# Four experts of a mixture layer: five of 22 hidden tiles with the rows stationary, and some whole 128-column products in the down projection

## The chip, the cores and the metric

One core of one Trainium2 chip runs the whole forward pass of a small network in one launch. The metric is the device time of that launch in microseconds (us). Everything is in fp32.

## The reference, cut to what matters

Four layers act on 256 tokens of width 1024. The change is in the feed-forward part of the second layer, a mixture of eight experts with the two best experts for each token:

```python
def moe_swiglu(u, router_w, w1, w3, w2):          # u: 256 tokens x 1024
    logits = (tokens @ router_w).astype(F32)
    top_vals, top_idx = lax.top_k(logits, TOP_K)  # TOP_K = 2
    gates = jax.nn.softmax(top_vals, axis=-1)
    ...
    def run_block(args):
        tok_idx, e = args
        xb = tokens[tok_idx]
        return (jax.nn.silu(xb @ w1[e]) * (xb @ w3[e])) @ w2[e]   # 1024 -> 2816 -> 1024
    ...
    out = jnp.zeros((N, D), y.dtype).at[slot_tok].add(y * slot_g)
```

## The kernel before

All weights of the program come through one stream of 1 MB chunks, in the order in which they are used. SyncE issues one DMA for a chunk into a ring of nine slots (`sb_ring`) once TensorE has finished with the chunk that was there nine places before. An expert takes 33 chunks: 22 hold one hidden tile each (128 of the 2816 hidden features, its columns of w1 and of w3), 11 hold w2.

Experts are sorted by how many tokens chose them, and each has room for a fixed number of rows n: 98, 88, 80, 72 and four times 64 (one of these is expert 0, which comes first). They run in the order 64, 98, 64, 88, 80, 64, 72, 64, and their places in this order are e = 0 to 7. So e = 1, 3, 4 and 6 are the **larger experts** (98, 88, 80, 72 rows), and only they are touched. The 64-row experts run with other code (`few_rows`, L1794), in which the rows are already stationary.

A larger expert has two phases.

- **Hidden phase**, `hidden_tile` (L1704), for m = 0 to 21. The weights are the stationary operand, in two halves of 64 columns (`sides`: columns 0 to 63 and 64 to 127), each with its own half of TensorE's columns; the gathered rows `UCT` (128 features x n) move. A tile has 2 (w1, w3) x 8 (kt) x 2 (sides) = 32 products. ScalarE then takes the Silu of the w1 part (L1934), VectorE multiplies with the w3 part (`hidden_out`, L2047) into `H[:, m]`. Tile m uses PSUM bank m % 4.
- **Down phase**, `down` (L1715), for o = 0 to 7: 22 products over m for each side, again with 64 columns of w2 stationary and `H[:, m, 0:n]` moving, into one PSUM bank. After `down(e, o)` come the transpose of the previous output tile (`turn`, L1835) and, from o = 2 on, its placing back to the 256 tokens with a one-hot matrix (`place`, L1843).

In the hidden phase the last placing of the expert before (`place_last`) stands behind tile 0 and two transposes of the gates (`spread_gates`) behind tile 4. The order on each engine is that of the written code; semaphores alone couple the engines. An fp32 product appears in the trace as two weight loads and two matmul records, so a hidden tile has 64 records of each, and a `down` has 88.

Of the kernel before, what the change touches and what calls it, by code (L numbers as in the profile page):

```python
# [16 lines left out]
ALU = mybir.AluOpType  # L17
ACT = mybir.ActivationFunctionType
AX = mybir.AxisListType.X

P = 128
D = 1024
KT = D // P
T = 256
# [3 lines left out]
FT = FF // P  # L28
NE = 8
BLOCKS = 16  # L30
# [14 lines left out]
PLACES = [(0, HALF)] + [(1 + r, RANK_CAPS[r]) for r in RANK_ORDER]  # L45
FEW = [n == HALF for _c, n in PLACES]
# [15 lines left out]
EXPERT_CH = FFN_CH  # L62
# [8 lines left out]
PRE_CH = MOD_CH + IN0_CH + OUT_CH + FFN_CH + MOD_CH + LAYERS * ADA_CH + PW1_CH + OUT_CH  # L71
STREAM_CH = PRE_CH + NE * EXPERT_CH + LAYERS * L2_CH
HOMES = (6144, 10752, 13104, 15968)

# [215 lines left out]
def build(nc, a):  # L292

    ctx = ExitStack()
    with ctx:
# [24 lines left out]
        PS = ctx.enter_context(nc.psum_tensor("PS", [P, 8, 512], F32))  # L320
# [18 lines left out]
        ones, ident = const("ones"), const("ident")  # L339
# [6 lines left out]
        ws = Stream(nc, ring, a["stream"], landed, [area(at, CH) for at in HOMES], home_landed, PRE_CH - OUT_CH + RING)  # L346
# [927 lines left out]
        done = {}  # L1274
# [207 lines left out]
        for m in range(KT):  # L1482
# [9 lines left out]
            stop = TAPS_BEFORE_GATE[m + 1] if m + 1 < KT else len(order)  # L1492
# [52 lines left out]
        H = area(0, FT * T).rearrange("p (k t) -> p k t", k=FT)  # L1545
        EX = area(FT * T, 2 * T).rearrange("p (b t) -> p b t", b=2)
        UTM = UC.rearrange("p k (t c) -> p t k c", t=2)
        UCT = area(8192, KT * CAP).rearrange("p (k c) -> p k c", k=KT)
        S1 = area(9216, 2 * CAP).rearrange("p (t c) -> p t c", t=2)
        SG = area(9472, 2 * P).rearrange("p (t c) -> p t c", t=2)  # L1550
        HQ = area(15712, 2 * P).rearrange("p (b c) -> p b c", b=2)
# [101 lines left out]
        with Stage(nc, "experts", ["s1_built", "sg_built", "left_done", "right_done", "silu_ready", "hidden", "sg_turned", "pl_copied",  # L1653
# [9 lines left out]
            sides = ((0, left_done, y_left, gathered_left), (64, right_done, y_right, gathered_right))  # L1663
            chunks_at = [sum(FT if FEW[i] else COUNTED for i in range(e)) for e in range(NE + 1)]
            turns_at = [KT * sum(not FEW[i] for i in range(e)) for e in range(NE + 1)]
            pairs_at = [FT // 2 * sum(FEW[:e]) for e in range(NE + 1)]

            def over_capacity(eng):
                return eng.value_load(full_flag[0:1, 0:1], min_val=0, max_val=1)
# [33 lines left out]
            def _(pe):  # L1703
                def hidden_tile(e, m, src, n):  # L1704

                    w = ws.chunk(first + e * EXPERT_CH + m).rearrange("p (n k c) -> p n k c", n=2, k=KT)
                    for h in range(2):
                        for kt in range(KT):
                            for c, side_done, _y, _g in sides:
                                ins = pe.matmul(PS[c:c + 64, m % 4, h * T:h * T + n], w[:, h, kt, c:c + 64], src[:, kt, 0:n],  # L1710
                                                start=(kt == 0), stop=(kt == KT - 1))
                                if h == 1 and kt == KT - 1:
                                    ins.then_inc(side_done, 1)

                def down(e, o, n):  # L1715

                    for m in range(FT):
                        b = o * FT + m
                        g = first + e * EXPERT_CH + FT + b // BLOCKS
                        if b % BLOCKS == 0 or m == 0:  # L1720
                            ws.wait(pe, g)
                        if o == 0 and m >= FT - 3:
                            pe.wait_ge(hidden, e * FT + m + 1)
                        w = ws.chunk(g)[:, (b % BLOCKS) * P:(b % BLOCKS + 1) * P]
                        for c, side_done, y_done, _g in sides:
                            ins = pe.matmul(PS[c:c + 64, 4 + o % 2, 0:n], w[:, c:c + 64], H[:, m, 0:n],  # L1726
                                            start=(m == 0), stop=(m == FT - 1))
                            if m == FT - 1:
                                ins.then_inc(y_done, 1)
                            elif b % BLOCKS == BLOCKS - 1 and not FEW[e]:  # L1730
                                ins.then_inc(side_done, 1)
# [121 lines left out]
                def within_capacity():  # L1853

                    pe.wait_ge(s1_built, 2)
                    gather(0, 0)
                    gather(0, 1)
                    for e in range(NE):
                        pe.wait_ge(u_copied, 2 * e + 2)
                        if FEW[e]:  # L1860
                            few_rows(e)
                            continue
                        for m in range(FT):
                            ws.wait(pe, first + e * EXPERT_CH + m)
                            if m >= 4:
                                pe.wait_ge(hidden, e * FT + m - 3)
                            elif e and m < 2:
                                pe.wait_ge(yc_copied, e * KT - 1 + m)
                            elif e:
                                pe.wait_ge(y_added, e * KT - 3 + m)  # L1870
                            hidden_tile(e, m, UCT, PLACES[e][1])
                            if m == 0 and e:
                                place_last(e - 1)
                            if m == 4:
                                spread_gates(e)
                        for o in range(KT):
                            if o >= 2:
                                pe.wait_ge(y_copied, turns_at[e] + o - 1)
                            else:
                                pe.wait_ge(hidden, e * FT + FT - 3)  # L1880
                            down(e, o, PLACES[e][1])
                            if o >= 1:
                                turn(e, o - 1)
                            if o >= 2:
                                place(e, o - 2)
                            if o == KT - 2 and e + 1 < NE:
                                pe.wait_ge(s1_built, 2 * e + 4)
                                gather(e + 1, 0)
                        if e + 1 < NE:
                            pe.wait_ge(pl_copied, e + 1)  # L1890
                            gather(e + 1, 1)
                        turn(e, KT - 1)
                        place(e, KT - 2)
                    place_last(NE - 1)
# [29 lines left out]
            def _(act):  # L1924
                def silus(e, n):

                    if e:
                        act.wait_ge(hidden, e * FT)
                    for m in range(FT):
                        act.wait_ge(left_done, chunks_at[e] + m + 1)  # L1930
                        act.wait_ge(right_done, chunks_at[e] + m + 1)
                        if m >= 2:
                            act.wait_ge(hidden, e * FT + m - 1)
                        nc.scalar.activation(EX[:, m % 2, 0:n], PS[:, m % 4, 0:n], ACT.Silu).then_inc(silu_ready, 1)  # L1934
                        if n < T and m == 5:
                            copy_gates(e, n)

# [76 lines left out]
            def _(dve):  # L2014
# [29 lines left out]
                def hidden_out(e, m, n):  # L2044

                    dve.wait_ge(silu_ready, e * FT + m + 1)
                    dve.tensor_tensor(H[:, m, 0:n], PS[:, m % 4, T:T + n], EX[:, m % 2, 0:n], ALU.mult).then_inc(hidden, 1)  # L2047

                def add_placed(e, o):

                    dve.wait_ge(placed, e * KT + o + 1)
                    dve.tensor_tensor(YT[:, o, :], YT[:, o, :], PS[:, 2 + o % 2, 0:T], ALU.add).then_inc(y_added, 1)
# [41 lines left out]
                def within_capacity():  # L2094

                    one_hot(0, S1, 0, s1_built)
                    one_hot(0, SG, 2, sg_built)
                    rank_tables()
                    for e in range(NE):
                        if FEW[e]:  # L2100
                            few_rows(e)
                            continue
                        for m in range(FT):
                            if e and m == 1:
                                add_last(e - 1)
                                dve.wait_ge(sg_turned, e)
                                one_hot(e, SG, 2, sg_built)
                            if m == 6 and e + 1 < NE:
                                next_rows(e)
                            hidden_out(e, m, PLACES[e][1])  # L2110
                        for o in range(KT):
                            dve.wait_ge(turned, turns_at[e] + o + 1)
                            if e * KT + o >= 2:
                                dve.wait_ge(placed, e * KT + o - 1)
                            n = PLACES[e][1]
                            dve.tensor_copy(YC[0:n, o % 2, :], PS[0:n, o % 2, 0:P]).then_inc(yc_copied, 1)
                            if 1 <= o < KT - 1:
                                add_placed(e, o - 1)
                        add_placed(e, KT - 2)
                    add_last(NE - 1)  # L2120
# [688 lines left out]
```

## Time and profile before

| what | value |
|---|---|
| runs | 2008.72, 2016.44, 2013.85 us; median 2013.85 us |
| profiled execution | 2011.3 us, its span 2009.5 us |
| TensorE (PE) busy | 1806.1 us, 90% of the span |
| VectorE, ScalarE busy | 41%, 19% |
| granted TensorE clock | 0.945 of full speed over the span |
| read from HBM | 476.32 MB, 238 GB/s over the span |
| the eight experts | 782.9 us to about 1484 us of the span |
| the four larger ones in it | 852.5 to 957.2, 1031.9 to 1137.5, 1137.5 to 1235.3, 1309.0 to 1411.3 us |

The busy time of TensorE is that of its matmul records, whose ends are modelled; how long work on it takes is better read from one start to the next. PEld is TensorE's loading of weights. "issue" as the cause of a wait says that the engine waited for nothing that the profile shows. A form as `128*64 128x98` is a product with 128 rows and 64 columns of stationary weights and 98 moving columns.

### The profile page before, as it was taken

To read this page: it belongs to the slowest core of one execution; us is meant where nothing else is said; L and a number is where in the kernel's file an instruction comes from. 1 tells how busy PE (TensorE), PEld (TensorE's weight loads), DVE (VectorE), ACT (ScalarE), POOL (GpSimd) and SP (SyncE) were. 2 spreads that over 40 slices of the span, in tenths; PEclk is the share of its full clock that TensorE was granted. 3 is DMA by queue.
4 is the path that set the end of the run, shared out by engine and by line. 5 is a ranking of instruction groups with operands and counts; after the bars stand their busy time and mean duration, and the time that the engine had idled before them with its cause. 6 is when DMAs were issued, how large, how long until landed. Compare 5 with 4: busy or idle time off the path is not lost. (4 is left out here: it accounts for less than half of the span.)

```text
span 2009.5 us, 43104 instructions
## 1 busy us (share of the span) xinstructions
PE 1806.1 (90%) x18202; PEld 1474.0 (73%) x18202; DVE 825.6 (41%) x2248; ACT 391.2 (19%) x1107; POOL 2.3 (0%) x6
## 2 busy tenths in 40 slices
PE   6999897999989887999988989978969998899987
PEld 4686666888868765789687887777658876688766
DVE  3756562778958812111110101011123766227651
ACT  3332333000014232000000000000021233112331
POOL 0000000000000000000000000000000000000000
PEclk8999998999999886999999999999989988899988
DMA  9622332899973222999999999999983412234100
GB/s 391 242 106 89 121 143 88 313 359 354 382 287 126 98 112 106 398 417 345 388 419 390 326 368 354 421 418 370 377 367 126 168 64 84 84 126 168 43 1 21
DMA packets 67909, 480.22 MB, mean 239 GB/s; under 512 B 7424, under 2 KB 9728, under 8 KB 9856
## 3 DMA queue, kind: packets, MB, share of 16 engines
q1 hardware_dynamic: 67712, 477.39, 60.7%
q8 instruction: 148, 2.42, 0.5%
q14 instruction: 49, 0.40, 0.1%
HBM read 476.32 MB, written 1.05 MB: 238 GB/s over the span
## 5 line engine op out<-in xcount | busy, mean ns | idle before, releaser
L518 PE MATMUL PS<-sb_U,sb_ring 128*128 128x256 f32 (+1 forms) x1456 | 376.5, 417 | 16.3 <-PEq L249 9.9
L518 PEld LDWEIGHTS PS<-sb_U,sb_ring 128*128 128x128 f32 x1456 | 284.3, 198 | 96.1 <-issue 59.6
L1710 PE MATMUL PS<-sb_arena,sb_ring 128*64 128x98 f32 (+3 forms) x5632 | 221.8, 239 | 38.4 <-issue 36.3
L1710 PEld LDWEIGHTS PS<-sb_arena,sb_ring 128*64 128x64 f32 x5632 | 214.6, 139 | 46.5 <-issue 43.6
L1738 PE MATMUL PS<-sb_ring,sb_arena 128*64 128x256 f32 x1344 | 158.4, 384 | 4.8 <-issue 4.2
L518 PE MATMUL PS<-sb_arena 128*64 128x128 f32 (+9 forms) x884 | 153.7, 350 | 7.2 <-DVE sb_arena L751 4.4
L789 PE MATMUL PS<-sb_U,sb_ring 128*128 128x256 f32 x704 | 155.5, 383 | 4.7 <-PEq L249 4.7
L789 PEld LDWEIGHTS PS<-sb_U,sb_ring 128*128 128x128 f32 x704 | 134.8, 192 | 25.3 <-issue 7.4
L518 PEld LDWEIGHTS PS<-sb_arena 64*128 64x128 f32 (+4 forms) x884 | 108.9, 176 | 46.0 <-issue 25.7
L374 DVE SCALAR_TENSOR_TENSOR sb_arena<-sb_ring,sb_cs,sb_arena 128x256 f32<-128x256 f32 x280 | 135.8, 485 | 10.0
L1738 PEld LDWEIGHTS PS<-sb_ring,sb_arena 128*64 128x64 f32 x1344 | 98.3, 137 | 51.5 <-issue 7.1
L518 PE MATMUL PS<-sb_YT,sb_ring 128*128 128x256 f32 x512 | 125.5, 401 | 3.9 <-ACT sb_YT L677 2.0
L1726 PE MATMUL PS<-sb_arena,sb_ring 128*64 128x98 f32 (+3 forms) x2816 | 111.6, 238 | 11.6 <-issue 11.6
L2047 DVE TENSOR_TENSOR sb_arena<-PS,sb_arena 128x98 f32<-128x98 f32 (+3 forms) x88 | 21.7, 246 | 239.0 <-ACT sb_arena L1934 239.0
L1726 PEld LDWEIGHTS PS<-sb_arena,sb_ring 128*64 128x64 f32 x2816 | 105.8, 137 | 19.0 <-issue 13.1
L518 PEld LDWEIGHTS PS<-sb_YT,sb_ring 128*128 128x128 f32 x512 | 100.0, 201 | 19.3 <-issue 5.9
L518 PE MATMUL PS<-sb_ring,sb_U 128*128 128x256 f32 x448 | 103.0, 386 | 0.0
L518 PEld LDWEIGHTS PS<-sb_ring,sb_U 128*128 128x128 f32 x448 | 85.8, 193 | 16.3 <-issue 5.1
L1762 PE MATMUL PS<-sb_ring,sb_arena 128*64 128x128 f32 x1408 | 84.9, 274 | 11.9 <-DMA sb_ring<-stream 11.9
L1762 PEld LDWEIGHTS PS<-sb_ring,sb_arena 128*64 128x64 f32 x1408 | 78.6, 137 | 17.1 <-DMA sb_ring<-stream 14.5
L374 DVE SCALAR_TENSOR_TENSOR sb_arena<-sb_ring,sb_small,sb_arena 128x256 f32<-128x256 f32 x168 | 81.5, 485 | 6.0
L809 PE MATMUL PS<-sb_arena,sb_ring 128*128 128x256 f32 x352 | 78.5, 382 | 0.0
(344 smaller groups left out, 1622.6 us busy)
## 6 DMA issues: line engine op xcount, KB each, us to landing
sb_ring<-stream SPq DMA_DIRECT2D x446, 1024.0 KB, 8.2
sb_arena<-stream SPq DMA_DIRECT2D x4, 1024.0 KB, 7.9
sb_consts<-consts SPq DMA_DIRECT2D x1, 1773.5 KB, 26.3
sb_U<-ctxT SPq DMA_DIRECT2D x1, 1024.0 KB, 7.5
sb_XT<-xT SPq DMA_DIRECT2D x1, 1024.0 KB, 9.3
out<-sb_XT SPq DMA_DIRECT2D x8, 128.0 KB, 2.0
sb_small<-small SPq DMA_DIRECT2D x1, 292.0 KB, 2.7
sb_consts<-consts SPq DMA_DIRECT2D x1, 129.0 KB, 2.7
```

The costliest lines, as they stand in the source:

```text
L374: ins = dve.scalar_tensor_tensor(out=o, in0=w[:, :, kt, :], scalar=vec[:, kt:kt + 1], in1=o, op0=ALU.mult, op1=ALU.add)
L518: ins = pe.transpose(o, l, r) if t.turn else pe.matmul(o, l, r, start=s, stop=e)
L789: ins = pe.matmul(PS[:, m % 4, h * T:(h + 1) * T], w[:, h, kt, :], src[:, kt, :], start=(kt == 0), stop=(kt == KT - 1))
L809: ins = pe.matmul(PS[:, 4 + o % 3, 0:T], w[:, (b % BLOCKS) * P:(b % BLOCKS + 1) * P], H[:, m, :], start=(m == 0), stop=(m == FT - 1))
L1710: ins = pe.matmul(PS[c:c + 64, m % 4, h * T:h * T + n], w[:, h, kt, c:c + 64], src[:, kt, 0:n], start=(kt == 0), stop=(kt == KT - 1))
L1726: ins = pe.matmul(PS[c:c + 64, 4 + o % 2, 0:n], w[:, c:c + 64], H[:, m, 0:n], start=(m == 0), stop=(m == FT - 1))
L1738: ins = pe.matmul(PS[c:c + HALF, j % 4, 0:2 * P].rearrange("p (n c) -> p n c", n=2), UCT[:, kt, 0:HALF], ws_[z][:, :, kt, :], start=(kt == ...
L1762: ins = pe.matmul(PS[c:c + HALF, 4 + q % 2, 0:P], H[:, m // 2, HALF * (m % 2):HALF * (m % 2 + 1)], ws.chunk(g)[:, (b % BLOCKS) * P:(b % BL ...
L2047: dve.tensor_tensor(H[:, m, 0:n], PS[:, m % 4, T:T + n], EX[:, m % 2, 0:n], ALU.mult).then_inc(hidden, 1)
```

## The change

For the larger experts, tiles m = 3, 7, 11, 15, 19 (`ROW_TILES`) are computed by `row_tile`: the rows `UCT[:, kt, 0:n]` are stationary (n columns, on the undivided array), and the 256 columns of w1 and w3 move; the result has a token on each partition. VectorE multiplies into `HQ[0:n]`, TensorE turns that with one transpose (`turn_row_tile`) behind the next tile, and VectorE copies the turned tile into `H[:, m]`. In `down`, for some m (`WHOLE`: m % 8 in (2, 5) for 98 and 88 rows, in (2, 4, 6) for 80 and 72 rows), one product with all 128 columns of the weights takes the place of the two with 64.

```diff
+WHOLE = {98: (2, 5), 88: (2, 5), 80: (2, 4, 6), 72: (2, 4, 6)}
+ROW_TILES = (3, 7, 11, 15, 19)
...
+                def row_tile(e, m, n):
+
+                    w = ws.chunk(first + e * EXPERT_CH + m).rearrange("p (n k c) -> p n k c", n=2, k=KT)
+                    out = PS[0:n, m % 4, 0:2 * P].rearrange("p (n c) -> p n c", n=2)
+                    for kt in range(KT - 1):
+                        pe.matmul(out, UCT[:, kt, 0:n], w[:, :, kt, :], start=(kt == 0), stop=False)
+                    for h, done in enumerate((left_done, right_done)):
+                        pe.matmul(out[:, h, :], UCT[:, KT - 1, 0:n], w[:, h, KT - 1, :], start=False, stop=(h == 1)).then_inc(done, 1)
+
+                def turn_row_tile(e, m, n):
+
+                    pe.wait_ge(hq_built, pairs_at[e] + ROW_TILES.index(m) + 1)
+                    pe.transpose(PS[:, 5, 0:n], HQ[0:n, 0, :], ident[0:n, 0:n]).then_inc(hq_turned, 1)
+
                 def down(e, o, n):
...
                         w = ws.chunk(g)[:, (b % BLOCKS) * P:(b % BLOCKS + 1) * P]
+                        if m % KT in WHOLE.get(n, ()) and 0 < m < FT - 1 and b % BLOCKS < BLOCKS - 1:
+                            pe.matmul(PS[:, 4 + o % 2, 0:n], w, H[:, m, 0:n], start=False, stop=False)
+                            continue
...
-                            hidden_tile(e, m, UCT, PLACES[e][1])
+                            if m in ROW_TILES:
+                                row_tile(e, m, PLACES[e][1])
+                            else:
+                                hidden_tile(e, m, UCT, PLACES[e][1])
+                            if m - 1 in ROW_TILES:
+                                turn_row_tile(e, m - 1, PLACES[e][1])
...
+                        if n < T and m in ROW_TILES:
+                            nc.scalar.activation(EX[0:n, m % 2, 0:P], PS[0:n, m % 4, 0:P], ACT.Silu).then_inc(silu_ready, 1)
+                        else:
+                            nc.scalar.activation(EX[:, m % 2, 0:n], PS[:, m % 4, 0:n], ACT.Silu).then_inc(silu_ready, 1)
...
+                def row_tile_out(e, m, n):
+
+                    dve.wait_ge(silu_ready, e * FT + m + 1)
+                    dve.tensor_tensor(HQ[0:n, 0, :], PS[0:n, m % 4, P:2 * P], EX[0:n, m % 2, 0:P], ALU.mult).then_inc(hq_built, 1)
+                    dve.wait_ge(hq_turned, pairs_at[e] + ROW_TILES.index(m) + 1)
+                    dve.tensor_copy(H[:, m, 0:n], PS[:, 5, 0:n]).then_inc(hidden, 1)
```

How this moves the instructions is seen at three places of e = 1 (98 rows). Here every row is one kind of product with its output's partitions and columns, and `x` counts products.

TensorE in the hidden phase, before (L1710 is `hidden_tile`, L1791 the transposes of the gates, L1726 is `down`):

```order
L1710 MATMUL PS<-sb_arena,sb_ring 64x98 x32
L1776 MATMUL PS<-sb_arena 128x256 x2
L1710 MATMUL PS<-sb_arena,sb_ring 64x98 x128
L1791 MATMUL PS<-sb_consts,sb_arena 98x128 x2
L1710 MATMUL PS<-sb_arena,sb_ring 64x98 x544
L1726 MATMUL PS<-sb_arena,sb_ring 64x98 x88
```

TensorE in the same place of the changed kernel (L1713 is `hidden_tile`, L1723 and L1725 are `row_tile`, L1730 is `turn_row_tile`, L1811 the gates):

```order
L1713 MATMUL PS<-sb_arena,sb_ring 64x98 x64
L1723 MATMUL PS<-sb_ring,sb_arena 98x256 x7
L1725 MATMUL PS<-sb_ring,sb_arena 98x128 x2
L1713 MATMUL PS<-sb_arena,sb_ring 64x98 x32
L1730 MATMUL PS<-sb_consts,sb_arena 128x98
L1811 MATMUL PS<-sb_consts,sb_arena 98x128 x2
L1713 MATMUL PS<-sb_arena,sb_ring 64x98 x64
L1723 MATMUL PS<-sb_ring,sb_arena 98x256 x7
L1725 MATMUL PS<-sb_ring,sb_arena 98x128 x2
```

Nine products and one transpose stand where 32 products stood, and each of the two is between products on half the columns.

TensorE in the down phase: before, from `down(e, 1)` on, 44 products on half the columns at a time, with the transpose (L1841) and the placing (L1851) between:

```order
L1726 MATMUL PS<-sb_arena,sb_ring 64x98 x44
L1841 MATMUL PS<-sb_consts,sb_arena 98x128
L1851 MATMUL PS<-sb_arena 128x256
L1726 MATMUL PS<-sb_arena,sb_ring 64x98 x44
L1841 MATMUL PS<-sb_consts,sb_arena 98x128
```

The same stretch of the changed kernel (L1746 are the halves, L1743 the whole products, L1861 the transpose, L1871 the placing):

```order
L1746 MATMUL PS<-sb_arena,sb_ring 64x98 x8
L1743 MATMUL PS<-sb_arena,sb_ring 128x98
L1746 MATMUL PS<-sb_arena,sb_ring 64x98 x6
L1861 MATMUL PS<-sb_consts,sb_arena 98x128
L1871 MATMUL PS<-sb_arena 128x256
L1746 MATMUL PS<-sb_arena,sb_ring 64x98 x4
L1743 MATMUL PS<-sb_arena,sb_ring 128x98
L1746 MATMUL PS<-sb_arena,sb_ring 64x98 x4
L1743 MATMUL PS<-sb_arena,sb_ring 128x98
L1746 MATMUL PS<-sb_arena,sb_ring 64x98 x8
L1743 MATMUL PS<-sb_arena,sb_ring 128x98
L1746 MATMUL PS<-sb_arena,sb_ring 64x98 x14
```

The whole products stand one by one between pairs of halves, never two together. Over the eight output tiles there are 38 of them with 98 and with 88 rows each, and 64 with 80 and with 72 rows each.

VectorE in the hidden phase, changed kernel (L2075 is `hidden_out`, L2080 and L2082 are `row_tile_out`, L2070 the one-hot rows of the next expert); before, there was one product of 128x98 (L2047) for each tile:

```order
L2075 TENSOR_TENSOR sb_arena<-PS,sb_arena 128x98 x2
L2080 TENSOR_TENSOR sb_arena<-PS,sb_arena 98x128
L2082 COPY sb_arena<-PS 128x98
L2075 TENSOR_TENSOR sb_arena<-PS,sb_arena 128x98 x2
L2070 TENSOR_SCALAR sb_arena<-sb_consts,sb_arena 128x64 x2
L2075 TENSOR_TENSOR sb_arena<-PS,sb_arena 128x98
```

Between L2080 and L2082 VectorE waits for the transpose, which stands behind the next tile on TensorE; the product of that next tile is queued behind it.

## Rows read from the trace of the kernel before

**Rows 1.** The page: busy times, and queues (packets, MB, share)

```profile
PE 1806.1 (90%) x18202; PEld 1474.0 (73%) x18202; DVE 825.6 (41%) x2248; ACT 391.2 (19%) x1107; POOL 2.3 (0%) x6
...
q8 instruction: 148, 2.42, 0.5%
```

**Rows 2.** Windows: down phases of e = 1, 3, 4, 6, then their hidden phases

```profile
919.40:957.20 37.80, 37.80 (x796) 34.41 (x791) 5.08 (x15) 3.04 (x11) 0.00 (x0) 1.00 0.89 335
1100.00:1137.50 37.50, 35.42 (x787) 31.74 (x783) 5.07 (x15) 3.04 (x11) 0.00 (x0) 1.00 0.92 323
1198.80:1235.30 36.50, 32.70 (x782) 29.10 (x777) 5.03 (x15) 2.71 (x11) 0.00 (x0) 1.00 0.95 364
1375.10:1411.30 36.20, 30.50 (x780) 26.99 (x774) 5.01 (x15) 2.63 (x11) 0.00 (x0) 1.00 0.93 342
852.50:919.40 66.90, 62.57 (x1414) 60.65 (x1416) 7.09 (x26) 5.58 (x22) 0.00 (x0) 1.00 1.00 406
1031.90:1100.00 68.10, 57.68 (x1423) 55.21 (x1425) 6.87 (x26) 5.47 (x24) 0.00 (x0) 1.00 1.00 404
1137.50:1198.80 61.30, 54.09 (x1428) 52.19 (x1429) 6.85 (x28) 5.45 (x24) 0.00 (x0) 0.97 0.94 351
1309.10:1375.10 66.00, 51.34 (x1432) 49.52 (x1434) 6.48 (x26) 5.31 (x23) 0.00 (x0) 0.95 1.01 417
```

**Rows 3.** SyncE's waits in the experts, 780 to 1490 us (us, times, longest)

```profile
SPq L1680 <- PE PS L1710: 219.4, 88, 5.0
...
SPq L1680 <- PE PS L1726: 104.4, 40, 4.0
```

**Rows 4.** Timeline, hidden phase of e = 1, 98 rows (start, us, engine, line)

```profile
855.41 0.70 PE L1776 MATMUL PS<-sb_arena 64*128 64x256 f32 x4
855.63 0.25 ACT L1934 ACTIVATE sb_arena<-PS 128x98 f32<-128x98 f32 x1 [3.13 <-PE PS L1710]
...
859.10 0.25 ACT L1934 ACTIVATE sb_arena<-PS 128x98 f32<-128x98 f32 x1 [3.22 <-PE PS L1710]
...
861.79 0.25 ACT L1934 ACTIVATE sb_arena<-PS 128x98 f32<-128x98 f32 x1 [2.44 <-PE PS L1710]
...
864.50 0.25 ACT L1934 ACTIVATE sb_arena<-PS 128x98 f32<-128x98 f32 x1 [2.46 <-PE PS L1710]
```

**Rows 5.** Timeline, hidden phase of e = 6, 72 rows

```profile
1314.25 0.23 ACT L1934 ACTIVATE sb_arena<-PS 128x72 f32<-128x72 f32 x1 [2.53 <-PE PS L1710]
...
1316.24 0.23 ACT L1934 ACTIVATE sb_arena<-PS 128x72 f32<-128x72 f32 x1 [1.76 <-PE PS L1710]
...
1323.25 4.22 PE L1710 MATMUL PS<-sb_arena,sb_ring 128*64 128x72 f32 x127 [1.60 <-issue]
...
1329.51 5.80 PE L1710 MATMUL PS<-sb_arena,sb_ring 128*64 128x72 f32 x127 [2.04 <-issue]
...
1335.52 4.22 PE L1710 MATMUL PS<-sb_arena,sb_ring 128*64 128x72 f32 x127 [0.22 <-issue]
```

**Rows 6.** Timeline, TensorE: products with 256 moving columns; with 8

```profile
399.66 2.32 PE L789 MATMUL PS<-sb_U,sb_ring 128*128 128x256 f32 x10
401.91 0.42 PE L386 MATMUL PS<-sb_arena,sb_consts 128*32 128x256 f32 x4
...
107.88 2.84 PE L518 MATMUL PS<-sb_consts,sb_arena 8*128 8x8 f32 x24
110.65 0.70 PE L518 MATMUL PS<-sb_arena,sb_consts 128*128 128x512 f32 x1
```

**Rows 7.** Timeline, TensorE in the hidden phase of e = 0 (a 64-row expert)

```profile
814.11 0.33 PE L1748 MATMUL PS<-sb_consts,sb_arena 128*128 128x128 f32 x1
814.38 3.67 PE L1738 MATMUL PS<-sb_ring,sb_arena 128*64 128x256 f32 x32
817.98 0.33 PE L1748 MATMUL PS<-sb_consts,sb_arena 128*128 128x128 f32 x1
```

**Rows 8.** Timeline, down phase of e = 6, 72 rows: end of one `down`, start of the next

```profile
1392.41 0.60 PE L1851 MATMUL PS<-sb_arena 72*128 72x256 f32 x2
...
1392.94 2.97 PE L1726 MATMUL PS<-sb_arena,sb_ring 128*64 128x72 f32 x88
...
1395.84 0.11 PEld L1841 LDWEIGHTS PS<-sb_consts,sb_arena 128*72 128x72 f32 x1
```

More of the change, by code:

```diff
@@ L1665, in build @@
             turns_at = [KT * sum(not FEW[i] for i in range(e)) for e in range(NE + 1)]
-            pairs_at = [FT // 2 * sum(FEW[:e]) for e in range(NE + 1)]
+            pairs_at = [sum(FT // 2 if FEW[i] else len(ROW_TILES) for i in range(e)) for e in range(NE + 1)]
             def over_capacity(eng):
@@ L1933, in silus @@
                             act.wait_ge(hidden, e * FT + m - 1)
-                        nc.scalar.activation(EX[:, m % 2, 0:n], PS[:, m % 4, 0:n], ACT.Silu).then_inc(silu_ready, 1)
+                        if n < T and m in ROW_TILES:
+                            nc.scalar.activation(EX[0:n, m % 2, 0:P], PS[0:n, m % 4, 0:P], ACT.Silu).then_inc(silu_ready, 1)
+                        else:
+                            nc.scalar.activation(EX[:, m % 2, 0:n], PS[:, m % 4, 0:n], ACT.Silu).then_inc(silu_ready, 1)
                         if n < T and m == 5:
@@ L2109, in within_capacity @@
                                 next_rows(e)
-                            hidden_out(e, m, PLACES[e][1])
+                            if m in ROW_TILES:
+                                row_tile_out(e, m, PLACES[e][1])
+                            else:
+                                hidden_out(e, m, PLACES[e][1])
                         for o in range(KT):
```

## The prediction

> **What bounds the kernel now.** The page comes first: TensorE is busy for 90% of the span, VectorE for 41%, ScalarE for 19% [rows 1], so only TensorE's own time or the weights' arrival can matter. Next, SyncE's waits in the experts: in the larger ones it waits for TensorE to give slots back, 219 us behind L1710 and 104 us behind L1726 [rows 3]. The ring is full and the transfers wait for TensorE. Then the windows of the four larger experts [rows 2]: the down phases move only 323 to 364 GB/s, while 417 are reached in one of the hidden phases, so in the down phases the transfers have room. TensorE sets the pace of all eight phases.
>
> What sets TensorE's pace? The Silu of one tile follows the Silu of the tile before by 2.71 us with 98 rows (861.79 to 864.50) [rows 4] and by 1.99 us with 72 (1314.25 to 1316.24) [rows 5]. 2.71/98 and 1.99/72 are both 0.0277 us a row: undisturbed, a tile costs its moving columns and nothing else, which gives 2.43 and 2.21 us for 88 and 80 rows. One pair of halves (c = 0 and c = 64 run beside each other) is a sixteenth of a tile: 0.169, 0.152, 0.138 and 0.124 us.
>
> But the phases don't get shorter in that measure. Twenty-two undisturbed tiles would take 59.6, 53.5, 48.6 and 43.8 us, and about 1.2 us go to the placing behind tile 0 (3.47 - 2.71 = 0.76 us more, 855.63 to 859.10 [rows 4]) and the gates behind tile 4 (some 0.4, my estimate from the same kind of insertion). The windows show 66.9, 68.1, 61.3 and 66.0 us [rows 2]. The excess is 6.1, 13.4, 11.5 and 21.0 us, together 52 us: the fewer rows, the more is lost. Its form is told by the timeline with 72 rows: stretches of 127 matmul records (one more is missing) begin at 1323.25, 1329.51 and 1335.52, each behind a wait for "issue" of up to 2.04 us [rows 5]. Every 128 records, that is 256 instructions with their weight loads, something takes 6.0 to 6.3 us, whatever the rows. The page's instruction queue moved 148 packets and 2.42 MB, 16 KB each [rows 1]; I read the waits as TensorE's sequencer waiting for its next 16 KB. The clock dips too there, to 0.95 with 72 rows and 0.97 with 80 [rows 2], and 127 records once took 5.80 us instead of 4.22 [rows 5]. So fewer instructions can give something back, at most these 52 us in the hidden phases.
>
> In the down phases, the one with 98 rows has no idle time at all (37.80 busy of 37.80 [rows 2]). Its 8 x 22 pairs take 29.7 us, so the rest (transposes, placings, gathers) takes 8.1. The same 8.1 on top of the pairs of the others (26.8, 24.3, 21.8) leaves an excess of 2.6, 4.1 and 6.3 us, 13 us together.
>
> **What the change adds.** Both parts put products on the undivided array between products on its halves. The trace of before has such insertions and their price.
>
> *Entering and leaving.* In the 64-row expert one transpose (128*128) stands between groups of 16 pairs with 256 moving columns. A round takes 817.98 - 814.11 = 3.87 us [rows 7]. A record with 256 moving columns takes 0.215 us when nothing disturbs (ten of them from 399.66 to 401.91, less 0.10 for the change at the end, by the next step) [rows 6], so 16 pairs take 3.44 us, and the one record of the transpose costs **0.42 us**. With the placing the same comes out: 0.76 us, of which two steps of 0.215 us are the products themselves; 0.33 us is the price of going in and out [rows 4]. The end of a placing shows the way out alone: 1392.41 to 1392.94 is 0.53 us, 2 x 0.215 plus 0.10 [rows 8]. And 44 steps of a 72-row `down`, from 1392.94 to the transpose at 1395.84, take 2.90 us where 22 x 0.124 make 2.73 [rows 8]: the way in, and the first weights behind a way out, make the other 0.17. So the array runs empty in both directions, about 0.10 us each, and then loads weights that nothing hides.
>
> The Trainium skill says this as a rule (TensorEngine Tiling (Array Packing), Key Properties): changing the tiling mode drains the engine. It gives no time; the trace agrees, with the 0.33 us above for going in and out. It is a rule that speaks against this change.
>
> *Weight loads of 128 columns.* Where almost nothing moves, a record with 128 columns of weights takes 2.77 us / 24 = 0.115 us (107.88 to 110.65) and no less [rows 6]. The streaming of 98 columns or fewer is below that (half of 0.169 us), so for a whole product the weight load counts: I take 0.11 us a record.
>
> *A whole product* has two records, lone between pairs: 0.42 for the first with both switches, 0.11 for the second, **0.53 us**. It replaces a pair: + 0.36, 0.38, 0.39 and 0.41 us for 98, 88, 80, 72 rows. With 38, 38, 64 and 64 of them: 13.7 + 14.4 + 25.0 + 26.2 = **79.3 us**. Against that stands the excess of the down phases: with 10 to 18% fewer records and a slower TensorE, none of the 13 us should be left. Net of the down phases: **+ 66 us**. Bounds for the one whole product: from 0.22 (two weight loads, switching free) to about 0.60 (the 0.76 us of the placing, less its 0.43 of streaming, plus two weight loads and some).
>
> *A row tile*: in 0.10, first weights 0.11, 14 records of 256 columns at 0.215 (3.01), 4 records of 128 columns at 0.11 (0.44), out 0.15: 3.8 us. Its transpose: the 0.42 us above. Together 4.2 us instead of 2.71, 2.43, 2.21, 1.99. It has 18 + 1 matmul records instead of 64. A hidden phase then takes 17 undisturbed tiles, 5 x 4.2 and 1.2: 68.3, 63.5, 59.8 and 56.0 us, together 247.6, against 262.3 now. Does the instruction supply still bind? 17 x 64 + 5 x 19 = 1183 records are 9.2 portions of 128, at 6.2 us 57 us: below 68 and 63, about as much as 60, above 56. I leave 3 us for what remains with 80 and 72 rows. Hidden phases: **- 12 us** (bounds: - 14.7 with no excess left, 0 if half the waits stay because portions without a row tile still starve).
>
> *At no cost:* ScalarE's Silu, one for one. VectorE's product of the next tile is queued behind the wait for the transpose, but that transpose is issued a whole tile (2 us or more) after the row tile's end, while Silu and product take about 0.25 us each (the Silu's 0.25 us [rows 4]); H is wanted only four tiles later by the next user of the bank, and by `down` after tile 21. If that cover went, each row tile would cost some 0.5 us, 10 us in all. Tile 19 is the last; two tiles stand between it and `down`.
>
> **Who hides the 66 us?** Nothing that I see: in the down phase nobody but TensorE is late, and the transfers, with more time, only fill the ring earlier. The 64-row experts after it then start with a full ring, as most do already; that may give back 1 or 2 us.
>
> **Sum**: 66 - 12 = + 54, rounded up to + 55 us. On the profiled execution's 2011.3 us that is 2066; the median of the runs is 2.5 us higher: **2069 us**.
>
> **Rivals.**
>
> 1. *Switching is nearly free inside a stretch (faster).* The trace's switches all stand beside other changes of work; perhaps the next weights are taken ahead of products still running. Then a whole product costs its two weight loads, 0.22 us: + 0.05, 0.07, 0.08, 0.10 us, together 16 us, less 13 = + 3 us. A row tile with transpose costs 3.6 us: phases of 65, 60.5, 57 and 57 us, - 22. Sum - 19: **1995 us**. It decides at the point where the 204 whole products and 40 other insertions cost 55/244 = 0.22 us less each than I say, so with a switch there and back of about 0.1 us instead of 0.31. Against it: each of the three kinds of insertion in rows 4, 7 and 8 pays the full price, with the same products before and behind. 0.12. The Trainium skill (TensorE: Matmul & The Clock Gate, Step-by-step: what each phase is for) says that weight loads are pulled ahead of products in flight if they go to the background weight buffer, which would lead here; the trace shows it only while the division of the array stays the same.
> 2. *The waits for instructions are worth more than I think*: switches fall into time that TensorE would have waited anyway, and clock dips go. At most the 13 and 52 us that are counted, but with whole products at 0.45 us (63 us) and the hidden phases at - 20, the sum is about + 30: **2044 us**, still within the likeliest case's range; with 0.35 us each + 10 and no clear change. 0.05 for within 0.5%.
> 3. *The clock falls.* The array then stands empty for a third of the down phase. The dips of before came with waits of 2 us [rows 5]; drains of 0.1 to 0.3 us are shorter, so I don't expect it. If half of the down phases ran at the speed of the 5.80 us stretch, 40% of 107 us more: **2110 us**. 0.05.
>
> **Chances and range.** My case has 0.78, with its own range 2040 to 2090 (whole products 0.45 to 0.60 us are -16 and +14, hidden phases -3 and +12). Rival 1 has 0.12, no clear change 0.05, rival 3 0.05. To hold the time 8 times in 10, the range runs from 2012, which takes in the case of no clear change, to 2095. A measurement of this kernel can tell about 0.5%, 10 us. Faster 0.12, same 0.05, slower 0.83.
>
> **What would show it.** Down phases of 51, 49, 57 and 56 us with the clock at 1.00; a start of a whole product followed by the next pair about 0.4 us later; hidden phases of 68, 63, 60 and 57 us, with tiles after a row tile undisturbed, and few waits for "issue" left. A row tile's Silu should come 3.8 us after the one before. I am wrong if a `down` with 72 rows takes 4 us rather than 6.8, if the 64-row experts get shorter by several us each, or if the hidden phases keep their excess.

## The result: 2.65% slower, and the profile after

The changed kernel takes 2065.36 us in the median of four runs (2059.53 to 2069.51), the kernel before 2011.28 us (2007.83 to 2016.44). The ratio is 1.0265, with a 95% interval from 1.0226 to 1.0303: 54 us slower by the medians and 53 by the ratio, where 55 were forecast. The profiled execution of the changed kernel took 2069.5 us. Two executions of later kernels, one of `all_whole` (2099.50 us) and one of `one_column` (2073.72 us), had a lower granted clock over the whole span (0.928 and 0.929) and are in no ratio or median here.

The page of the changed kernel, to be held against [rows 1]; TensorE has 1308 matmul records fewer and is busy 102 us longer:

```profile
PE 1907.8 (92%) x16894; PEld 1515.2 (73%) x16894; DVE 829.3 (40%) x2268; ACT 392.3 (19%) x1107; POOL 2.3 (0%) x6
...
q8 instruction: 137, 2.24, 0.4%
```

The same eight windows as in [rows 2], down phases of e = 1, 3, 4, 6 and then their hidden phases (start and end, length, busy time and records of PE, PEld, DVE, ACT, POOL, granted clock, DMA share, GB/s):

```profile
923.90:975.60 51.70, 51.70 (x715) 40.08 (x710) 5.12 (x15) 3.05 (x11) 0.00 (x0) 1.00 0.68 239
1114.80:1164.10 49.30, 49.30 (x711) 38.76 (x706) 5.08 (x15) 3.05 (x11) 0.00 (x0) 1.00 0.76 267
1224.70:1281.80 57.10, 57.10 (x662) 42.92 (x658) 5.07 (x15) 2.91 (x11) 0.00 (x0) 1.00 0.63 229
1414.20:1469.20 55.00, 55.00 (x658) 42.29 (x654) 5.05 (x15) 2.82 (x11) 0.00 (x0) 1.00 0.75 282
855.70:923.90 68.20, 68.16 (x1196) 61.65 (x1197) 8.07 (x31) 5.71 (x22) 0.00 (x0) 1.00 1.00 403
1050.80:1114.80 64.00, 63.89 (x1197) 56.72 (x1197) 7.83 (x31) 5.57 (x24) 0.00 (x0) 1.00 1.01 414
1164.10:1224.70 60.60, 60.28 (x1196) 52.66 (x1195) 7.90 (x32) 5.44 (x22) 0.00 (x0) 1.00 0.95 358
1355.30:1414.20 58.90, 56.77 (x1197) 48.67 (x1197) 7.46 (x31) 5.36 (x23) 0.00 (x0) 1.00 1.01 419
```

The down phases sum to 213.1 us instead of 148.0 (+ 65.1), the hidden phases to 251.7 instead of 262.3 (- 10.6). That is all of it but 3 us, by which the experts begin later in this execution, in stages that are the same in both kernels. The transfers had even more room in the down phases (229 to 282 GB/s), and TensorE shows no idle time there.

Where the down phases lose it is seen in the timeline of TensorE with 72 rows, a stretch of one output tile (start, us, line, form, records):

```profile
1433.23 0.44 PE L1743 MATMUL PS<-sb_arena,sb_ring 128*128 128x72 f32 x2
1433.60 0.35 PE L1746 MATMUL PS<-sb_arena,sb_ring 128*64 128x72 f32 x4
1433.87 0.44 PE L1743 MATMUL PS<-sb_arena,sb_ring 128*128 128x72 f32 x2
1434.25 0.35 PE L1746 MATMUL PS<-sb_arena,sb_ring 128*64 128x72 f32 x4
1434.52 0.44 PE L1743 MATMUL PS<-sb_arena,sb_ring 128*128 128x72 f32 x2
```

The durations are modelled; the starts tell. A whole product (L1743) and one pair of halves (L1746, four records) come round every 0.64 to 0.65 us (1433.23, 1433.87, 1434.52). Where two pairs of halves stood, they took 2 x 0.124 us. So a whole product costs 0.40 us more than the pair that it replaces.

A row tile and its transpose in the hidden phase of the same expert, to be held against [rows 5]:

```profile
1374.50 0.23 ACT L1962 ACTIVATE sb_arena<-PS 128x72 f32<-128x72 f32 x1 [2.34 <-PE PS L1713]
...
1378.11 0.27 ACT L1960 ACTIVATE sb_arena<-PS 72x128 f32<-72x128 f32 x1 [3.38 <-PE PS L1725]
...
1380.10 0.14 PEld L1730 LDWEIGHTS PS<-sb_consts,sb_arena 72*128 72x128 f32 x1
...
1380.30 0.23 ACT L1962 ACTIVATE sb_arena<-PS 128x72 f32<-128x72 f32 x1 [1.92 <-PE PS L1713]
```

The row tile's Silu (L1960) comes 3.61 us after the one before it, the next tile's 2.19 us later (0.2 more than undisturbed), and the tile after the transpose takes 2.36 us, or 2.6 with the gates in it. The waits for "issue" in this phase fell from 14.6 us (ten times) to 2.1 us (three times), and the granted clock rose from 0.95 to 1.00.

### The profile page after: what moved, and what is told of

It is laid out like the page before. It is cut to its first block and busy times, and to the rows that moved or that the text cites. A ratio compares the mean times of both kernels' runs of the same rounds, so it can differ in the third digit from the quotient of the medians.

```text
span 2066.9 us, 40508 instructions
## 1 busy us (share of the span) xinstructions
PE 1907.8 (92%) x16894; PEld 1515.2 (73%) x16894; DVE 829.3 (40%) x2268; ACT 392.3 (19%) x1107; POOL 2.3 (0%) x6
## 3 DMA queue, kind: packets, MB, share of 16 engines
q1 hardware_dynamic: 67712, 477.39, 59.2%
## 5 line engine op out<-in xcount | busy, mean ns | idle before, releaser
L1713 PE MATMUL PS<-sb_arena,sb_ring 128*64 128x98 f32 (+3 forms) x4352 | 171.5, 237 | 4.4 <-issue 2.4
L1713 PEld LDWEIGHTS PS<-sb_arena,sb_ring 128*64 128x64 f32 x4352 | 162.3, 136 | 12.8 <-issue 8.0
L1746 PE MATMUL PS<-sb_arena,sb_ring 128*64 128x98 f32 (+3 forms) x2000 | 124.5, 248 | 0.0
L1746 PEld LDWEIGHTS PS<-sb_arena,sb_ring 128*64 128x64 f32 x2000 | 86.5, 136 | 22.7 <-ACT sb_arena L2019 5.3
L1782 PE MATMUL PS<-sb_ring,sb_arena 128*64 128x128 f32 x1408 | 84.9, 274 | 11.9 <-DMA sb_ring<-stream 11.9
L1743 PE MATMUL PS<-sb_arena,sb_ring 128*128 128x72 f32 (+3 forms) x408 | 91.9, 307 | 0.0
L2154 DVE COPY sb_arena<-PS 98x128 f32<-98x128 f32 (+3 forms) x32 | 9.2, 288 | 188.0 <-PE PS L1861 188.0
```

The source lines that it names most:

```text
L1743: pe.matmul(PS[:, 4 + o % 2, 0:n], w, H[:, m, 0:n], start=False, stop=False)
L1782: ins = pe.matmul(PS[c:c + HALF, 4 + q % 2, 0:P], H[:, m // 2, HALF * (m % 2):HALF * (m % 2 + 1)], ws.chunk(g)[:, (b % BLOCKS) * P:(b % BL ...
```

## The experiments

**The theory.** TensorE's array can be whole or divided into halves of 64 columns. Each time the program goes from one to the other and back, it runs empty twice (0.10 us each) and loads weights that nothing hides. The whole products do that 204 times, for 0.4 us each. The row tiles do it too, but give it back, since they take 90 instructions away where TensorE waits for instructions. **The rivals:** a whole product is dear by itself (its load of 128 columns of weights, or its output on 128 partitions), wherever it stands; the row tiles are the loss; the gain of the row tiles comes back elsewhere; the waits for "issue" have nothing to do with instructions.

**1. The two parts apart** (`rows_only`, `whole_only`):

```diff
-WHOLE = {98: (2, 5), 88: (2, 5), 80: (2, 4, 6), 72: (2, 4, 6)}
+WHOLE = {}                       # rows_only
...
-ROW_TILES = (3, 7, 11, 15, 19)
+ROW_TILES = ()                   # whole_only
```

> The five row tiles alone; the down projection is that of the kernel before. My theory (each insertion of a product on the undivided array costs about 0.31 us for going in and out, and fewer instructions relieve TensorE's instruction supply): hidden phases 68, 64, 61, 59 us as in the changed kernel, down phases 38, 37, 37, 36 us as before; sum -10.6 us, so about 2001 us. Rival A (the row tiles are themselves the loss and the whole products are harmless): about 2060 us. Rival B (the saved waits come back in the next phase, since the weights' stream is the bound): about 2011 us.

> The whole products alone, all tiles with the weights stationary. My theory: down phases 52, 49, 57, 55 us as in the changed kernel, hidden phases with their waits as before (67, 68, 61, 66 us); +65 us, about 2076 us. Rival A: about 2011 us or less.

`rows_only`: ratio 0.9922 (0.9903 to 0.9941), median 1993.31 us; 15.7 us faster than before by the ratio (12 to 20 by the interval), where 10.6 were expected. `whole_only`: 1.0313 (1.0291 to 1.0334), median 2076.42 us, as expected. Windows of `rows_only`, hidden phases and then down phases:

```profile
848.10:916.40 68.30, 68.24 (x1197) 61.73 (x1199) 8.06 (x31) 5.75 (x24) 0.00 (x0) 1.00 1.00 402
1028.20:1092.40 64.20, 63.85 (x1197) 56.62 (x1199) 7.83 (x31) 5.57 (x23) 0.00 (x0) 1.00 1.01 417
1128.00:1187.80 59.80, 59.80 (x1198) 52.45 (x1199) 7.93 (x33) 5.52 (x24) 0.00 (x0) 1.00 0.95 366
1299.00:1356.90 57.90, 56.60 (x1200) 48.70 (x1202) 7.44 (x31) 5.33 (x23) 0.00 (x0) 1.00 1.01 419
916.40:953.60 37.20, 37.20 (x787) 33.95 (x782) 5.04 (x15) 2.98 (x11) 0.00 (x0) 1.00 0.90 331
1092.40:1128.00 35.60, 35.32 (x788) 31.82 (x784) 5.03 (x15) 3.02 (x11) 0.00 (x0) 1.00 0.96 370
1187.80:1225.40 37.60, 32.94 (x786) 29.25 (x782) 5.00 (x15) 2.83 (x11) 0.00 (x0) 1.00 0.92 345
1356.90:1394.70 37.80, 31.23 (x786) 27.42 (x782) 5.02 (x15) 2.82 (x11) 0.00 (x0) 1.00 1.00 408
```

The eight phases sum to 398.4 us, 11.9 less than before. The rest of the 15.7 is not seen in them, and is within what the interval leaves open. (The profiled execution was 24 us shorter than that of before; 3.7 of them lie ahead of the experts and 7 behind the last larger one, in stages that are the same.) The down phases of `whole_only` are those of the changed kernel to 0.2 us (51.6, 49.4, 56.9, 55.0). So the loss is all in the whole products and the row tiles are a gain. The hidden phases of `rows_only` are those of the changed kernel to 1 us. The two ratios alone would give + 47 us together, where the changed kernel has + 53, a difference that their intervals allow: neither part is seen to change what the other does.

**2. The same whole products, next to each other** (`whole_grouped`, no row tiles). Where a whole product must also tell that a chunk is used up, it is cut in two along the moving columns:

```diff
+WHOLE = {98: range(8, 13), 88: range(8, 13), 80: range(6, 14), 72: range(6, 14)}
...
+                        if m in WHOLE.get(n, ()):
+                            cuts = ((0, n // 2), (n // 2, n)) if m == FT - 1 or b % BLOCKS == BLOCKS - 1 else ((0, n),)
+                            for (lo, hi), (c, side_done, y_done, _g) in zip(cuts, sides):
+                                ins = pe.matmul(PS[:, 4 + o % 2, lo:hi], w, H[:, m, lo:hi], start=(m == 0), stop=(m == FT - 1 and hi == n))
```

> The same number of whole products, no row tiles, but next to each other: m = 8 to 12 with 98 and 88 rows, m = 6 to 13 with 80 and 72 (where a product must also tell that its chunk is done, it is cut in two along the moving columns). My theory (the price is the switch, paid once for each output tile, and 0.22 us for each whole product's two weight loads): 0.53 + 4 x 0.22 us against 5 pairs, or 0.53 + 7 x 0.22 against 8 pairs; + 4.5, 5.2, 7.7, 8.6 us, together +26, less up to 13 us of instruction waits: about 2011 + 13 to 20, 2024 to 2031 us. Rival C (a whole product costs what it costs, wherever it stands, by its weight load or its 128 columns of output): as whole_only, about 2076 us. Rival D (128 columns of weights are loaded behind the streaming and a group costs nothing but one switch): about 2008 us.

1.0073 (1.0053 to 1.0094), median 2026.06 us: 15 us slower than before, where 13 to 20 were expected. The four down phases:

```profile
921.10:963.70 42.60, 42.60 (x712) 37.55 (x707) 5.11 (x15) 3.05 (x11) 0.00 (x0) 1.00 0.82 295
1106.20:1147.50 41.30, 40.84 (x713) 35.93 (x708) 5.05 (x15) 3.05 (x11) 0.00 (x0) 1.00 0.84 307
1208.00:1248.90 40.90, 40.90 (x668) 36.43 (x664) 5.04 (x15) 2.91 (x11) 0.00 (x0) 1.00 0.87 322
1388.50:1428.00 39.50, 39.31 (x666) 35.10 (x662) 4.97 (x15) 2.81 (x11) 0.00 (x0) 1.00 0.87 321
```

Nearly the same products in nearly the same number (40 for 38 with 98 and with 88 rows, 64 as before with 80 and 72), and 49 of the 65 us are gone: with 72 rows, 39.5 instead of 55.0 us. What a whole product costs is mostly a matter of where it stands. The rival of a price that goes with the product is out.

**3. The group right behind the placing** (`whole_at_place`), which is on the undivided array anyway: `range(5)` and `range(8)` in place of the ranges above.

> As whole_grouped, but the group stands at the start of each output tile, m = 0 to 4 or m = 0 to 7, right behind the placing, which is itself on the undivided array. My theory: from the third output tile on the group needs no way in and out of its own; 6 x 0.31 us less in each down phase than in whole_grouped (42.5, 41.3, 40.8, 39.5 us): 40.6, 39.4, 38.9, 37.6 us; total 7 us below whole_grouped, about 2019 us. Rival: as whole_grouped, 2026 us.

1.0033 (1.0009 to 1.0057), median 2019.74 us. Phases of 40.7, 39.0, 39.0 and 37.4 us: 8.2 us less than `whole_grouped` in sum, for 24 goings in and out that fall away (six in each of four phases), 0.34 us each; 0.31 was expected.

**4. All products of the down phases whole** (`all_whole`, `range(FT)`):

> All products of the four larger experts' down projection on the undivided array, no row tiles (11 + 8 products of an expert are cut in two along the moving columns, for the semaphores). No switch inside a down, nor before its transpose and placing. My theory: each record is bound by its weight load, 0.11 us, whatever the rows: 8 x (22 + about 2.3) x 0.22 us = 43 us and about 5 us for transposes, placings and gathers: 47 to 48 us in all four down phases, +42 us, about 2053 us. Rival D (weights are loaded behind the streaming, records last as long as their columns stream): 8 x 22 x 0.169 us and less for fewer rows, phases of 35, 33, 30, 28 us, about 1990 us.

1.0242 (1.0217 to 1.0268), median 2063.52 us. Two of the four windows, with 98 and with 72 rows, and one output tile of the latter in the timeline:

```profile
920.70:969.90 49.20, 49.20 (x474) 47.96 (x473) 5.05 (x15) 3.00 (x11) 0.00 (x0) 1.00 0.71 253
...
1413.00:1462.20 49.20, 49.20 (x474) 47.89 (x474) 5.05 (x15) 2.85 (x11) 0.00 (x0) 1.00 0.74 260
```

```profile
1429.82 5.38 PE L1745 MATMUL PS<-sb_arena,sb_ring 128*128 128x72 f32 x47
1435.03 0.28 PE L1867 MATMUL PS<-sb_consts,sb_arena 128*72 128x128 f32 x1
```

Both phases take 49.2 us, whatever moves, and a record takes 5.21/47 = 0.111 us. TensorE's weight loads are busy for 47.9 of the 49.2 us. So the load of 128 columns of weights does bound a stream of nothing but whole products, as [rows 6] said, and is the smaller part of the price: 0.22 us a product, where a pair of halves takes 0.124 to 0.169. The forecast was too low here: the four phases take 49.2, 50.1, 49.2 and 49.2 us where 47 to 48 were expected, and the ratio says + 49 us where + 42 were.

**5. Nearly empty products** (`one_column`, in the kernel before, every product kept): 64 on the undivided array with 72 rows, 64 pairs on the halves with 80 rows; their results are not used.

```diff
+                        if m % KT in (2, 4, 6) and n == 72:
+                            pe.matmul(PS[:, 7, 511:512], w, H[:, m, 0:1], start=True, stop=True)
+                        if m % KT in (2, 4, 6) and n == 80:
+                            for c in (0, 64):
+                                pe.matmul(PS[c:c + 64, 7, 511:512], w[:, c:c + 64], H[:, m, 0:1], start=True, stop=True)
```

> The kernel before, with almost empty products added in the down phases at the places of the whole products, all products of before kept: in the 72-row expert 64 products of all 128 columns of the weights with one moving column, in the 80-row expert 64 pairs of halves with one moving column each (their results are not used). My theory: on the undivided array each costs way in 0.10, two weight loads 0.22, way out and first weights 0.15, about 0.45 us: 64 x 0.45 = 29 us, down phase of e = 6 from 36.4 to about 60 us; as halves each pair costs about 0.11 us, 7 us, down phase of e = 4 from 36.7 to about 40 us. Total about +27 us. Rival (small products on the undivided array cost only their weight loads, 0.22 us): e = 6 at 45 us, total +12 us.

```profile
1201.20:1242.90 41.70, 40.16 (x1043) 36.64 (x1037) 4.99 (x15) 2.84 (x11) 0.00 (x0) 1.00 0.87 309
1382.60:1441.80 59.20, 59.20 (x914) 50.30 (x911) 4.97 (x15) 2.80 (x11) 0.00 (x0) 1.00 0.61 221
```

With no work in them, 64 products on the undivided array lengthen the phase from 36.2 to 59.2 us. Over the 29.9 us of its own work (36.2 less the excess of 6.3) that is 29.3/64 = 0.46 us each; 0.45 was expected. The pairs on halves make 5.2 us (36.5 to 41.7), or by the same count, over 32.4 us of its own work, 9.3/64 = 0.15 us each, where 0.11 were expected. The ratio was 1.0139 (1.0087 to 1.0191), median 2038.76 us.

**6. Are the waits for "issue" a lack of instructions?** `nops` and `more_instr` add 16 instructions to each of the 22 hidden tiles of e = 6 in the kernel before.

```diff
+                            if n == 72:
+                                pe.wait_ge(s1_built, 2)      # more_instr; nops: pe.nop()
+                                pe.wait_ge(sg_built, 2)
+                                pe.wait_ge(u_copied, 2)
```

> The kernel before, with 16 empty TensorE instructions added to each hidden tile of the 72-row expert (e = 6), so 144 instead of 128 instructions, the products unchanged. My theory (in the hidden phases a portion of 256 instructions takes 6.0 to 6.3 us to arrive, whatever is in it): the hidden phase of e = 6 goes from 65.8 us to about 65.8 x 144/128 = 74 us; total +8 us, about 2019 us. Rival E (the waits for issue are waits for data or for the two small engines, and instructions are free): 66 us and no change.

> The kernel before with 16 more TensorE instructions for each hidden tile of the 72-row expert (waits on semaphores that were met long ago; the empty instructions of nops had not been put into the program at all). Tiles have 144 instead of 128 instructions and the same products. My theory (a portion of 256 instructions takes 6.0 to 6.3 us to arrive): the hidden phase of e = 6 goes from 65.8 us to 65.8 x 144/128 = 74 us, with undisturbed tiles still at 2.00 us and waits every 256 instructions; total +8 us. Rival E (the waits for issue are for something else, and instructions are free): 66 us and no change. Rival F (the added waits cost time themselves): undisturbed tiles longer than 2.00 us.

`nops` says nothing: ratio 1.0008 (0.9988 to 1.0028), and its page has the same 43104 instructions as before; the empty ones never entered the program. `more_instr` has 43457, 16 more in each of 22 tiles and one besides. Its ratio is 1.0047 (1.0017 to 1.0077), and the hidden phase of e = 6, with a stretch of TensorE in it:

```profile
1310.90:1384.00 73.10, 57.78 (x1422) 54.96 (x1424) 6.47 (x26) 5.10 (x22) 0.00 (x0) 0.91 0.93 363
...
1333.76 5.45 PE L1714 MATMUL PS<-sb_arena,sb_ring 128*64 128x72 f32 x113 [2.66 <-issue]
1340.65 1.55 PE L1714 MATMUL PS<-sb_arena,sb_ring 128*64 128x72 f32 x35 [1.44 <-issue]
```

73.1 us instead of 66.0, where 74 were expected, with the products unchanged. The last two tiles still took 2.00 and 2.08 us from Silu to Silu, which leaves at most 0.1 us a tile as a price of the added waits themselves (rival F).

That the instructions arrive late can be read from the two traces. Between two waits for "issue", TensorE ran 127 matmul records, 127 weight loads and 2 waits on semaphores before, and 113, 113 and about 30 with the added ones: 256 both times. The stretches from one such wait to the next average 6.2 us in both. And each of the ten waits for "issue" in this phase, in either kernel, ended 1.3 to 1.5 us after a packet of 16384 bytes had landed on the instruction queue (before: landed at 1321.94, 1328.08 and 1334.01 us, products again from 1323.25, 1329.51 and 1335.52 us [rows 5]). The granted clock of the window fell as well, from 0.95 to 0.91, but each stretch still ended with a wait for the next packet. What makes a portion take 6 us to come was not varied.

**7. Fewer, and paired, row tiles** (no whole products):

```diff
-ROW_TILES = (3, 7, 11, 15, 19)
+ROW_GROUPS = {98: ((7,), (15,)), 88: ((5,), (11,), (17,)), 80: ((4,), (9,), (13,), (18,)), 72: ((3,), (7,), (11,), (15,), (19,))}   # rows_fit
+ROW_GROUPS = {98: ((10, 11),), 88: ((5, 6), (14, 15)), 80: ((5, 6), (14, 15)), 72: ((3, 4), (10, 11), (17, 18))}   # rows_paired
```

> Row tiles alone, their number fitted to the expert: 2, 3, 4, 5 tiles with 98, 88, 80, 72 rows, down projection as before. My theory: a row tile adds 4.16 us less an undisturbed tile to TensorE's own time and takes 90 instructions (2.1 us) off the supply; the two are equal at about 2, 3.5, 4.5 and 5 tiles. Hidden phases 64, 61, 59, 58 us against 68.3, 64.2, 59.7, 57.9 with five tiles each: 8 us less than rows_only, about 1987 us. Rival: fewer row tiles leave the waits uneven and give no more than rows_only, about 1995 us.

> Row tiles alone, two next to each other with their two transposes together behind the next tile: one pair with 98 rows, two with 88 and 80, three with 72. My theory: a pair with its transposes costs about 7.7 us instead of 8.3, since the array changes its division 4 times instead of 8. Hidden phases 63.5, 60.5, 58, 57 us; 2 us below rows_fit, about 1985 us. Rival: the supply is less even with pairs and the phases are 2 to 3 us longer each than in rows_fit.

`rows_fit`: 0.9928 (0.9903 to 0.9953), median 1997.1 us, where 1987 was expected: no better than `rows_only`. Its hidden phases were 65.0, 62.3, 58.3 and 57.3 us, 7 less than those of `rows_only` and near what was worked out; its down phases were 37.9, 38.5, 36.5 and 38.9 us, 3.6 longer, and the two totals can't be told apart. In the down phases with 98 and 88 rows, where it has fewer row tiles than `rows_only`, the waits for "issue" grew from 0.3 to 2.9 us. That a hidden phase with more row tiles leaves instructions in hand for the next phase would explain it; this wasn't tested.

`rows_paired`: 1.0001 (0.9979 to 1.0022), median 2011.37 us, where 1985 was expected: all of the gain is gone. The expectation was wrong, the rival in it right, though too mild. Hidden phases of 66.1, 64.5, 61.1 and 65.6 us, where 63.5, 60.5, 58 and 57 were expected: 5 us less than before together, and the down phases after them are 4 us longer. A stretch with 72 rows shows both halves of it (L1724 and L1726 are a row tile, L1733 its transposes, L1714 tiles as before):

```profile
1339.97 3.19 PE L1724 MATMUL PS<-sb_ring,sb_arena 128*72 128x256 f32 x14
...
1345.67 0.34 PE L1733 MATMUL PS<-sb_consts,sb_arena 72*128 72x72 f32 x2
...
1345.94 4.21 PE L1714 MATMUL PS<-sb_arena,sb_ring 128*64 128x72 f32 x127
...
1351.25 4.31 PE L1714 MATMUL PS<-sb_arena,sb_ring 128*64 128x72 f32 x127 [1.09 <-issue]
...
1357.31 0.34 PE L1714 MATMUL PS<-sb_arena,sb_ring 128*64 128x72 f32 x2 [1.74 <-issue]
```

The second of two row tiles takes 3.46 us instead of 3.6, as it should. But between the pairs stand five plain tiles, and there the waits of 1 and 2 us are back, every 127 records (256 instructions), and with them a clock of 0.97: the first row tile of this pair, soon behind such a wait, took 4.8 us at a granted clock of 0.74. With 72 rows, six row tiles in three pairs leave 65.6 us and five spread ones 57.3. What counts is that they are spread.

## Why the prediction was right

- **Total.** 55 us forecast, 54 measured, by terms that held one by one: down phases 214.3 forecast and 213.1 measured, hidden phases 250.6 and 251.7. The 4 us between 2069 and the measured 2065.36 are mostly the kernel before, whose median was put 2.5 us too high (2013.85 for 2011.28).
- **The whole products.** Forecast + 0.36 to 0.41 us each, from a transpose between pairs and a placing in the hidden phase. Measured 0.40 us with 72 rows in the timeline, and 0.38 with 98: there the last undisturbed output tiles take 6.41 instead of 4.53 us, with five whole products in each. Down phases 51.5, 49.3, 57.4, 56.1 forecast, 51.7, 49.3, 57.1, 55.0 measured.
- **Switching is the price.** Forecast 0.31 us for in and out, measured 0.34 (experiment 3), and alone with its weight loads 0.46 for 0.45 (experiment 5). The Trainium skill's rule (TensorEngine Tiling (Array Packing), Key Properties: changing the mode drains the engine) spoke against this change, and the runs bear it out. Rival 1, with its free switches, is refuted by experiments 2 and 5. The Trainium skill (TensorE: Matmul & The Clock Gate, Step-by-step: what each phase is for) says that a weight load is pulled ahead of products in flight if it goes to the background weight buffer. Across a change of the array's division the runs show nothing of it: with one moving column there and back took 0.46 us, which leaves both weight loads (0.22 us) and both empty stretches (0.20 us) unhidden.
- **The weight loads.** Forecast 0.11 us a record, measured 0.111 (experiment 4).
- **The row tiles.** Forecast 3.8 us and 0.42 for the transpose, 4.2 together; measured 3.6, 0.2 on the next tile and 0.36 on the one after, 4.16. Of the 3.8 us that were forecast from Silu to Silu, the 0.2 us of the way out fall on the next tile. Hidden phases - 12 forecast, - 10.6 measured. The 3 us that I left for waits were about right: 58.9 us with 72 rows, against 56.0 undisturbed.
- **The excess of the down phases.** That none of the 13 us would be left holds: the idle time of these windows is gone.
- **The clock** stayed at 1.00 in the down phases, though the array stands empty for a part of them; rival 3 is out. Drains of 0.1 us are not what lowered it before.
- **The waits for "issue".** The reading as TensorE waiting for its next 16 KB is borne out by experiment 6. One detail was off: no record is missing from the stretches of 127; the other two of the 256 instructions are waits on semaphores.
- **Cover.** VectorE's wait for the transpose cost nothing, as argued: apart from the few waits for "issue", no plain tile behind a transpose shows more than the price of the transpose itself (with 72 rows 2.36 us, then 2.00 again).

The gain of the row tiles stands alone at 0.78%: 12 us from the phases was forecast, and 15.7 (12 to 20) is measured, so whether there is more to it than the phases show stays open.

## What to carry to other kernels

Look in the trace of the kernel you have for a product of the other kind between products of the main kind: the start of the next one, less the undisturbed pace, is the price of a switch, and here it was right to 10% (0.31 for 0.34 us). Products that change the division of TensorE's array belong together, best beside work that is on the undivided array already; even there they only lost less here, and no variant with whole products was faster than the kernel before. When TensorE waits for instructions, spread the form that needs fewer of them evenly; in clumps it gave nothing.

## What the runs showed of the hardware

- A switch there and back between the undivided array and halves of 64 columns costs 0.34 us (24 of them taken away, 8.2 us; 0.31 by the rows of before). A lone whole fp32 product between pairs of halves, switches and weight loads included, takes 0.46 us with 1 moving column, 0.52 with 72 and 0.55 with 98 (0.169 and 0.38 more).
- In a stream of whole products an fp32 record with 128 columns of weights takes 0.111 us; 72 and 98 moving columns cost the same there (49.2 us a phase).
- TensorE's instructions come in packets of 16 KB, 256 of them. In the hidden phase with 72 rows, where the DMA engines are busy all the time, a packet came every 6.0 to 6.3 us and products went on 1.3 to 1.5 us after it had landed, so that tiles with 128 instructions for 2.0 us of work lost a third of their time. The granted clock of the phase was 0.95, and 0.91 with 16 instructions more in each tile.
- An empty instruction asked for in the program may not be in it: the count on the page tells.
